# The query product of each attention head in three fp32r passes, and a later reload of the residual rows

### What does this kernel compute?

```python
def conv_mla_mixer(hn, positions, w_in, conv_w, q_norm, w_q_up, kv_norm, w_kv_up, w_out):
    proj = hn @ w_in
    xc, gb, gc, c_q, c_kv, k_pe = jnp.split(proj, EVEN_SPLITS, axis=-1)
    ...
    q = (rms_norm(c_q, q_norm) @ w_q_up).reshape(B_, S_, MLA_HEADS, QK_NOPE + QK_ROPE)   # 384 -> 8 heads x 96
    kv = (rms_norm(c_kv, kv_norm) @ w_kv_up).reshape(B_, S_, MLA_HEADS, QK_NOPE + V_DIM)
    ...
    y_b = causal_block_attention(q, k, v)
    return jnp.concatenate([y_a, y_b], axis=-1) @ w_out

def reference(...):
    h = x
    for i in range(DEPTH):
        h = h + mixer(rms_norm(h, norm_mix[i]))          # conv and attention, then spatial gating
        h = h + hierarchical_moe(rms_norm(h, norm_ffn[i]), ...)
        h = h + per_layer_embedding(h, p[i], ...)
    return rms_norm(h, final_norm)
```

### What does the change do?

The normalised latents `cq` and the weights of each head are split into a high part (ScalarE copy to fp32r) and a low part (VectorE subtraction), and the 14 query products made during attention run as nine fp32r matmuls in place of three f32 ones. The latents are split once, at the start of attention; the weights of the next head in steps 5 (high) and 6 (low) of each head. The high parts lie where `h` lies, so `h` is loaded from `x` only when the last query product has been made, in the last turn. The two query products made during the input projection, and the key products, stay f32.

```diff
+        cq_hi = nc.alloc_sbuf_tensor_at("cq_hi", [P, 3, T], F32R, offset=top[0])
+        wq_hi = nc.alloc_sbuf_tensor_at("wq_hi", [P, 2, 3 * P], F32R, offset=top[0] + 12 * T)
         h = keep("h", [P, NT, D])
...
+        cq_lo = nc.alloc_sbuf_tensor_at("cq_lo", [P, 3, T], F32R, offset=a0.at)
         cq = a0("cq", [P, 3, T])
...
+        wq_lo = nc.alloc_sbuf_tensor_at("wq_lo", [P, 2, 3 * P], F32R, offset=a0.at)
         wh = a0("wh", [P, 2, 3 * P])
...
+        s_q3h, s_q3l = Count(s_iwh, in_split(11)), Count(s_iwl, in_split(11))
...
+        def head_queries(pe, dst, hf, b):
+            for k in range(3):
+                ks, xs = slice(k * P, (k + 1) * P), slice(hf * 512, (hf + 1) * 512)
+                pe.matmul(dst, wq_hi[:, b, ks], cq_hi[:, k, xs], start=(k == 0), stop=False)
+                pe.matmul(dst, wq_hi[:, b, ks], cq_lo[:, k, xs], start=False, stop=False)
+                ins = pe.matmul(dst, wq_lo[:, b, ks], cq_hi[:, k, xs], start=False, stop=(k == 2))
+            return ins
+
+        def latent_hi(act):
+            act.wait_ge(s_in, len(GROUPS))
+            for k in range(3):
+                act.activation(cq_hi[:, k, :], cq[:, k, :], ACT.Copy).then_inc(s_iwh, 1)
+
+        def latent_lo(dve):
+            for k in range(3):
+                dve.wait_ge(*s_q3h(k + 1))
+                dve.tensor_tensor(cq_lo[:, k, :], cq[:, k, :], cq_hi[:, k, :].bitcast(F32), ALU.subtract).then_inc(s_iwl, 1)
+
+        def queries_hi(act, b):
+            return act.activation(wq_hi[:, b, :], wh[:, b, :], ACT.Copy).then_inc(s_iwh, 1)
+
+        def queries_lo(dve, b):
+            return dve.tensor_tensor(wq_lo[:, b, :], wh[:, b, :], wq_hi[:, b, :].bitcast(F32), ALU.subtract).then_inc(s_iwl, 1)
...
         def x_again_pool(pool):
-            pool.wait_ge(s_in, len(GROUPS))
+            pool.wait_ge(s_proj, 6 * (TURNS - 1) + 2)
...
                     if b < (2, 4)[u] and not (last and u == 1):
-                        if b == 0 and u == 0:
-                            pe.wait_ge(s_wh[1], 16 * i + 16)
-                        if b == 0 and u == 1:
+                        if b == 0:
+                            pe.wait_ge(s_iwl, 2 * i + (in_split(11) + 3 + 1 + u))
+                        if b == 2:
                             pe.wait_ge(s_wh[0], 32 * i + 64)
                         pe.wait_ge(s_qkv, 8 * i + (1 + 2 * u + (b if b < 3 else 4)))
-                        head_product(pe, bank(FILL[b]), b // 2, b % 2, 1 - u).then_inc(s_proj, 1)
+                        if b < 2:
+                            head_queries(pe, bank(FILL[b]), b, 1 - u).then_inc(s_proj, 1)
+                        else:
+                            head_product(pe, bank(FILL[b]), 1, b % 2, 0).then_inc(s_proj, 1)
...
                     pt_out(act, lambda o, x: act.activation(o, x, ACT.Copy), 0, s_pta, i, n)
+                    if b == 5 and not last:
+                        if u == 0:
+                            act.wait_ge(s_wh[0], 32 * i + 64)
+                        else:
+                            act.wait_ge(s_wh[1], 16 * i + 32)
+                        queries_hi(act, u)
...
             exps(0, 0)
+            latent_hi(act)
+            act.wait_ge(s_wh[1], 16)
+            queries_hi(act, 1)
             turns(act, turn)
...
                     pt_out(dve, dve.tensor_copy, 1, s_ptd, i, n)
+                    if b == 6 and not last:
+                        dve.wait_ge(s_iwh, 2 * i + (in_split(11) + 3 + 2 + u))
+                        queries_lo(dve, u)
...
             row_max(0, 0)
+            latent_lo(dve)
+            dve.wait_ge(*s_q3h(4))
+            queries_lo(dve, 1)
             with dve.Fori(0, TURNS - 1) as i:
...
             turns(pool, turn)
+            x_again_pool(pool)
...
             sums_pool(pool)
-            x_again_pool(pool)
             att_pool(pool)
```

### What does the profiler show before the change?

How to read it: one execution, slowest core, us unless ns; L and a number is a source line. 1 busy time by engine, 2 the same in 40 slices (tenths; PEclk the granted TensorE clock), 3 DMA queues, 4 the chain that set the end, 5 groups by cost and what they waited for, 6 DMA issues and landing times.

```text
span 2414.1 us, 29990 instructions
## 1 busy us (share of the span) xinstructions
PE 2290.3 (95%) x10880; PEld 1843.1 (76%) x10880; DVE 1584.3 (66%) x1421; ACT 1323.8 (55%) x1368; POOL 385.6 (16%) x343
## 2 busy tenths in 40 slices
PE   6999999899999999999959999999999999999687
PEld 5778566678688888888848877887688888888576
DVE  6172334533698888888865423535798888888764
ACT  4311334432388778787843333222778778788633
POOL 1100111000112122121123101000112122121130
PEclk8999999989999999999979999999999999999889
DMA  4100202001699999999961322214899999999741
GB/s 181 52 23 6 77 9 103 1 18 44 236 395 385 384 385 390 390 383 383 382 273 58 124 86 80 72 44 157 336 387 385 389 384 385 384 382 382 288 159 78
DMA packets 148200, 546.76 MB, mean 226 GB/s; under 512 B 18816, under 2 KB 20608, under 8 KB 143776
## 3 DMA queue, kind: packets, MB, share of 16 engines
q1 hardware_dynamic: 126304, 499.60, 54.3%
q0 software_dynamic: 19520, 37.79, 4.1%
q10 hardware_dynamic: 2304, 8.39, 0.9%
HBM read 524.73 MB, written 54.53 MB: 240 GB/s over the span
## 4 chain that ended last, share of the span: by engine, by line
PE 92%; DVE 2%; ACT 2%; DMA 2%; issue 1%; POOL 0%; SPq 0%; ACTq 0%; DVEq 0%; POOLq 0%
PE banks L1650 14%; PE banks L1652 14%; PE banks L1651 14%; PE banks L2276 8%; PE banks L300 5%; PE banks L302 5%; PE banks L301 5%; PE banks L602 3%; PE banks L604 3%; PE banks L603 3%; PE banks L894 2%; PE banks L1629 2%; PE banks L931 2%; PE banks L1359 2%; PE banks L575 2%
## 5 line engine op out<-in xcount | busy, mean ns | idle before, releaser
L1616 DVE TENSOR_TENSOR m__lo<-ring,m__hi 128x2048 fp32r<-128x2048 f32 x384 | 862.6, 2287 | 118.7 <-ACT m__hi L1613 118.5
L1613 ACT ACTIVATE m__hi<-ring 128x2048 fp32r<-128x2048 f32 x384 | 721.2, 1911 | 95.5 <-PE banks L1652 90.0
L1650 PE MATMUL banks<-m__hi,m__xh 128*128 128x512 f32 x1024 | 405.1, 396 | 7.3 <-DVE m__xl L1769 5.6
L1652 PE MATMUL banks<-m__hi,m__xl 128*128 128x512 f32 x1024 | 400.0, 391 | 0.0
L1651 PE MATMUL banks<-m__lo,m__xh 128*128 128x512 f32 x1024 | 399.7, 390 | 0.0
L1650 PEld LDWEIGHTS banks<-m__hi,m__xh 128*128 128x128 f32 x1024 | 192.9, 188 | 46.7 <-DVE m__xl L1769 6.0
L1652 PEld LDWEIGHTS banks<-m__hi,m__xl 128*128 128x128 f32 x1024 | 192.6, 188 | 40.5
L1651 PEld LDWEIGHTS banks<-m__lo,m__xh 128*128 128x128 f32 x1024 | 192.9, 188 | 38.2
L1816 POOL DMA_INDIRECT y_dram<-m__y,idx_y x64 | 65.3, 1020 | 880.5 <-ACT m__y L1742 880.5
L1650 PE MATMUL banks<-m__hi,m__hh 128*128 128x512 f32 x496 | 193.1, 389 | 0.0
L1652 PE MATMUL banks<-m__hi,m__hl 128*128 128x512 f32 x496 | 193.0, 389 | 0.0
(11 more groups left out here) (306 smaller groups left out, 3908.3 us busy)
## 6 DMA issues: line engine op xcount, KB each, us to landing
ring<-w_gate SPq DMA_DIRECT2D x128, 1024.0 KB, 9.9
ring<-w_up SPq DMA_DIRECT2D x128, 1024.0 KB, 11.5
ring<-w_down SPq DMA_DIRECT2D x128, 1024.0 KB, 10.2
p_rows<-y_dram SPq DMA_DIRECT2D x16, 1024.0 KB, 8.2
ring<-w_in_o SPq DMA_DIRECT2D x16, 1024.0 KB, 5.9
xn_dram<-m_n_xn SPq DMA_DIRECT2D x16, 512.0 KB, 2.6
p_dram<-m_g_stage ACTq DMA_DIRECT2D x16, 512.0 KB, 3.3
ring<-w_ple_gate SPq DMA_DIRECT2D x8, 1024.0 KB, 9.9
```

The source lines that it names most:

```text
L1613: eng.activation(self.hi[:, slot, :], src, ACT.Copy).then_inc(self.s_hi.sem, 1)
L1616: eng.tensor_tensor(self.lo[:, slot, :], src, self.hi[:, slot, :].bitcast(F32), ALU.subtract)\
L1650: pe.matmul(o, xhk, wh_, start=st, stop=False)
L1652: ins = pe.matmul(o, xlk, wh_, start=False, stop=en)
```

### How long did it take before?

| what | value |
|---|---|
| time, median of 3 runs | 2420.72 us (2420.03 to 2421.62) |
| profiled execution, its own time | 2415.92 us |
| profiled execution, span | 2414.1 us |
| busy share PE, DVE, ACT, POOL | 95%, 66%, 55%, 16% |
| granted clock of TensorE, mean | 0.976 |
| PE busy in 320 to 380 us (attention) | 57.64 of 60 us, clock 1.00 |
| PE busy in 460 to 500 us (last head) | 30.91 of 40 us, clock 0.84 |
| the 48 f32 matmuls of the query products (L575) | 96 instructions, 172.3 to 443.4 us |

### Did it help?

The kernel needs nearly the same time, 0.15% more.

| | before | changed |
|---|---|---|
| time, median of 20 runs each | 2420.42 us (2415.55 to 2421.70) | 2423.14 us (2418.96 to 2424.76) |
| ratio to before | | 1.0015, 95% interval 1.0009 to 1.0021 |
| profiled execution: time, span | 2415.92, 2414.1 us | 2421.74, 2419.8 us |
| granted clock of TensorE, mean of the profiled execution | 0.976 | 0.974 |

The ratio stands for 3.6 us slower (2.2 to 5.1); the two medians lie 2.7 us apart. The forecast was 0.4 us faster and no measurable change; the time lies in its range, its sign was wrong. The two profiled executions lie further apart than the medians, 5.8 us, as the one before is among the shortest of its kernel.

What follows compares the result with a forecast made beforehand. The prediction took TensorE to bound the attention stage: 7.8 us saved by shorter products, 5.4 us of wait and 2 us of low clock given back, so 0.4 us faster, 2420.3 us. The range was 2416.5 to 2424.5 us.

Steps and rivals of the forecast that it cites:

- TensorE sets the pace, so a shorter product shortens the stage.: Attention stage: TensorE is busy nearly throughout, with the query product in its order between a step's scores and transposes.
- Each product gains 0.56 us, 7.8 in all.: 14 query products in attention: nine matmuls at 0.23 us, 2.07 us, in place of 2.63 us each.
- The first product waits 5.4 us for the split.: Start of attention: TensorE idles once, about 5.4 us, for first copy, three subtractions, 0.45 us for weights, 0.5 us for exponential.
- The clock falls after the wait and costs about 2 us.: Around 270 us, after the idle stretch: a dip to granted clock 0.50, as seen at 474 to 476, costs about 2 us.
- The later splits and the reload are free.: Later weight splits, about half a microsecond per engine and head, fall into waits; the reload has some 50 us left.
- Sum: 0.4 us faster.: Whole kernel: 7.8 us saved, 5.4 and 2 given back, 0.4 us faster, 2420.3 us.
- The strongest way to slower: Start of attention: clock low for a dozen microseconds and longer copies, together 5 us more, 2426 us; slower had chance 0.13.

### Why was the prediction wrong?

- *TensorE sets the pace, so a shorter product shortens the stage.* Right. A turn of four query products went from 57.79 to 55.83 us, and with f32 products put back into the changed kernel it was 57.79 us again.
- *Each product gains 0.56 us, 7.8 in all.* A little too much: 0.49 us each, 6.9 us in all. I took nine matmuls at 0.23 us; the distance is 0.32 us behind the first of them (265.07 to 265.39 us), and the product takes 2.16 us in place of 2.07.
- *The first product waits 5.4 us for the split.* Right: 5.5 us. The halved durations of 2048-element rows held, 2.94 us for three copies, 3.50 us for three subtractions.
- *The clock falls after the wait and costs about 2 us.* Right in kind, somewhat small. The granted clock was 0.50 from 270 to 274 us, and the first product took 4.00 us instead of 2.16. With 0.7 us more up to the second product's start (1.56 against 0.85 us between the two) that is 2.6 us. With TensorE kept busy through the wait the clock stayed at 1.00 and the second product started 2.5 us earlier. The Trainium skill, on the page "TensorE: Matmul & The Clock Gate" in the section "HAM oscillation — how this bites in real kernels", describes this pattern, a wait that leaves the next work to start at the low clock; the trace agrees.
- *The later splits and the reload are free.* Right up to the last query product, not shown for the whole. The reload moved alone left the time at 2419.54 us against 2419.58 (interval from 2.4 less to 1.9 more). With the splits in place, the first of them early, and f32 products of the high parts, a turn was as long as before, but the kernel took 2423.32 us against 2420.79 (ratio 1.0011, 1.0002 to 1.0020).
- *Sum: 0.4 us faster.* This step failed. Up to the last query product the true sum is 5.5 + 2.6 - 6.9 = 1.2 us slower; the terms were off by 0.1, 0.6 and 0.9 us, all to the same side. And the sum ended there, as if what follows kept its length. It doesn't: 2.4 of the 3.6 us lie behind the last product. (The strongest way to slower has a slip of its own: 5 us on top of 2420.3 is 2425.3 and not 2426, and the stated range ends below both, at 2424.5.)

The main cause of the slowdown is that the split of the latents was put where TensorE has nothing else to do: 5.5 us of wait and 2.6 us of slower work behind it, against a gain of 6.9 us. With that split begun 15 us earlier, in a stage where ScalarE and VectorE wait anyway, the kernel took 2416.34 us, 6.5 us less than the changed one, and was 2.9 us faster than before. Up to the last query product it had gained 7.0 us in its trace, so it too loses some 4 us behind.

That second part, 2.4 us in the changed kernel, is seen in the traces as longer time at the lower clock. From 460 us on TensorE ran 120.6 us at half clock in the changed kernel and 103.9 us in the one before, in one execution of each. Two places stand out: the end of attention (0.76 against 0.93 in 502 to 520 us) and the second layer's router (0.83 against 1.00 in 1660 to 1690 us, 4.3 us longer). All five kernels traced with the splits have the router's low stretch, and all three without lack it: the one before, the one with the late reload alone, the one with a delay of 1.3 us alone. In the five the last head's end, from the last query product to the output projection, is also 0.7 to 2.4 us longer than in the three (57.3 to 57.7 against 55.3 to 56.6 us). As the execution traced before is one of the shortest of its kernel, the traces say where the time goes and not how much of it on average.

Why the splits bring this about isn't settled. The reload alone leaves the median as it was, though the last head's end was 1.3 us longer in its trace. The wait and the first fall of the clock aren't needed: without them, with the split early and f32 products, both places look as in the changed kernel. A move in time alone doesn't do it: with the 1.3 us of delay the router ran at 1.00, and it ran at 0.83 both where it was reached 3.6 us earlier than before and where 8.3 us later. TensorE's idle time shortly ahead of the router's low stretch is 0.94 to 0.95 us in all eight traces, so it isn't a longer wait there either. The Trainium skill, on the same page in the section "What's actually happening", says that the window in which the gate looks at TensorE runs freely and isn't reset by a kernel, so that the moment of a change depends on where the work falls in it. A low stretch that comes or stays away on the same code with the same idle time fits that; no run here decides it.

### What carries over to other kernels?

Work that a faster product needs once, such as splitting its operands, has to be placed where the engines that do it wait anyway and the product isn't next; here the place decided between 3.6 us slower and 2.9 us faster. Price an idle stretch of TensorE as its length and the slower work behind it: 5.5 us of wait cost 8.1 us. And compare traces of several kernels before a difference between two of them is put down to the change: one execution of each can differ by more than the medians do. When the terms of a sum cancel to less than the spread between executions of one kernel (here 2415.5 to 2421.7 us before), give the sign little weight: low-clock stretches far behind the change can add to it.

### What did the runs show of the hardware?

- A short delay need not make a kernel measurably slower: with 1.3 us of matmuls for nothing put in at the start of attention, the median was 2417.94 us against 2420.79 (ratio 0.9993, 0.9984 to 1.0002).
- The same code with the same idle time ahead of it (0.94 to 0.95 us) ran at full clock in three kernels and had 10.2 us of half clock in five, which made this stretch 4.1 to 4.4 us longer (27.7 against 23.3 to 23.6 us of wait for its result).
- More half clock need not mean later: the kernel before reached the first scores at 263.42 us with 13.7 us of half clock in its first 60 us, the one with the delay, which lies behind them, at 264.32 us with 3.4 us. A mean clock of the whole kernel therefore doesn't tell where the time went.
- The times of one kernel fall in groups: of 27 executions of the kernel before, 6 took 2415.3 to 2415.7 us, all at a mean clock of 0.976, and 21 took 2418.6 to 2421.7 us at 0.973 to 0.977.
- A three-pass fp32r product pays an entry of about 0.1 us after other matmuls: 0.32 to 0.34 us behind its first matmul, 0.23 us behind the others.
